# Values ahead of the projection and gate halves in each attention slot

## What was changed

In TensorE's list, the values of a slot come directly behind the scores of the slot two ahead, and the projection and gate halves of the slot come behind the values. The lists of the other engines stay as they are.

```diff
     for n, slot in enumerate(slots):
         if n + 2 < len(slots):
             scores(slots[n + 2].b)
+        values(slot.b)
         for u, half in slot.pieces:
             unit(u, half)
-        values(slot.b)
     mix(0)
```

## What the kernel has to compute

```python
proj = jnp.einsum('bsd,de->bse', h, w_in[l])
q, k, v, glu, gates = jnp.split(proj, SPLIT_POINTS, axis=-1)
q = apply_rope(q.reshape(B, S, N_HEADS, 2, HEAD_DIM), cos, sin)
k = apply_rope(k.reshape(B, S, N_HEADS, 2, HEAD_DIM), cos, sin)
...
for i in range(seq // Q_BLOCK):          # chunk_causal_diff_attention
    ...
    s = jnp.einsum('bhcqd,bhckd->bhcqk', qb, kb).astype(jnp.float32) * scale
    ...
    s = jnp.where(mask, s, neg)
    p = jax.nn.softmax(s, axis=-1)
    a = p[:, :, 0] - lam * p[:, :, 1]
    outs.append(jnp.einsum('bhqk,bhkv->bhqv', a.astype(v.dtype), v[:, :, :kend]))
...
g = jax.nn.sigmoid(gates + b_gate[l])
g_att, g_conv = jnp.split(g, 2, axis=-1)
mixed = jnp.einsum('bsd,de->bse', g_att * att + g_conv * conv, w_out[l])
```

## The kernel as it stood

| what | value |
|---|---|
| time, median of 3 runs | 1955.31 us (1952.19 to 1961.27) |
| profiled execution: its time | 1951.69 us |
| profiled execution: span of the slowest core | 1950.7 us (cores 1933.1 to 1950.7) |
| busy: PE, PEld, DVE, ACT, POOL | 1691.1, 1027.9, 925.4, 876.1, 446.3 us |
| scores, L751 | 4352 matmuls, 229.9 us |
| values, L770 | 4352 matmuls, 353.9 us |
| exponentials, L951 | 576, 599.1 us |
| masks, L1184 | 128, 59.6 us |
| chain that ended last | PE 75%, DVE 8%, DMA 6%, issue 5%, ACT 3% |

### One profiled run, no edit

How to read it: one execution, slowest core, us unless ns; L and a number is a source line. 1 busy time by engine, 2 the same in 40 slices (tenths; PEclk the granted TensorE clock), 3 DMA queues, 4 the chain that set the end, 5 groups by cost and what they waited for, 6 DMA issues and landing times.

```text
span 1950.7 us, 42619 instructions; the slowest of 8 cores (1933.1 to 1950.7 us)
## 1 busy us (share of the span) xinstructions
PE 1691.1 (87%) x15488; PEld 1027.9 (53%) x15488; DVE 925.4 (47%) x2445; ACT 876.1 (45%) x1047; POOL 446.3 (23%) x960
## 2 busy tenths in 40 slices
PE   3478954439999999999999999998959999999998
PEld 1255533215676766666666666665524444444443
DVE  1475322203555556465555646553354547175344
ACT  0021242431577766766667666666823123041120
POOL 3022221413334333343333433231000000000000
PEclk9789977779999999999999999999979999999999
DMA  9965444621426223441432412027144555655552
GB/s 149 187 159 160 136 124 122 101 65 28 55 40 87 41 43 66 61 77 32 77 56 37 77 18 32 18 35 157 21 132 151 173 172 163 183 198 145 168 183 83
DMA packets 161275, 195.74 MB, mean 100 GB/s; under 512 B 124080, under 2 KB 137904, under 8 KB 150192
## 3 DMA queue, kind: packets, MB, share of 16 engines
q1 hardware_dynamic: 137536, 130.39, 25.8%
q0 software_dynamic: 23536, 62.63, 16.9%
HBM read 189.54 MB, written 45.09 MB: 120 GB/s over the span
## 4 chain that ended last, share of the span: by engine, by line
PE 75%; DVE 8%; DMA 6%; issue 5%; ACT 3%; SPq 2%; POOL 1%; DVEq 0%; ACTq 0%; POOLq 0%
PE P L727 15%; PE P L770 12%; PE P L832 11%; PE P L863 10%; PE P L751 9%; PE P L731 6%; PE P L647 3%; PE P L695 2%; PE P L793 2%; PE P L664 2%; ACT cm L913 2%; PE P L852 1%; SPq L359 1%; DVE Wm L1072 1%; DMA xo_bf<-xoT 1%
## 5 line engine op out<-in xcount | busy, mean ns | idle before, releaser
L951 ACT ACTIVATE PT<-P,cst 128x1024 bf16<-128x1024 f32 (+1 forms) x576 | 599.1, 1066 | 151.2 <-PE P L751 145.9
L770 PE MATMUL P<-VX,PT 128*128 128x129 bf16 x4352 | 353.9, 222 | 23.5 <-DVE PT L1184 23.2
L770 PEld LDWEIGHTS P<-VX,PT 128*128 128x128 bf16 x4352 | 293.8, 99 | 91.0 <-issue 37.2
L751 PE MATMUL P<-KQ 64*128 64x128 bf16 x4352 | 229.9, 220 | 15.0 <-ACT PT L951 7.7
L1174 DVE CAST VX<-P 128x128 bf16<-128x128 f32 x256 | 74.5, 291 | 281.3 <-PE P L727 281.2
L727 PE MATMUL P<-wqkv,xo_bf 128*128 128x384 bf16 x1024 | 206.4, 329 | 0.0
L547 POOL TENSOR_TENSOR kq<-ra,rb 128x64 bf16<-128x64 f32 (+1 forms) x256 | 103.8, 405 | 426.7 <-DVE rb L1178 426.3
L1002 ACT ACTIVATE hr<-P,cst 128x512 f32<-128x512 f32 x128 | 86.4, 685 | 208.0 <-PE P L832 206.5
L751 PEld LDWEIGHTS P<-KQ 64*128 64x128 bf16 x4352 | 130.5, 95 | 80.4 <-issue 22.8
L727 PE MATMUL P<-wqkv,xn_bf 128*128 128x256 bf16 x1024 | 152.0, 276 | 0.0
L832 PE MATMUL P<-h1T,W 128*128 128x512 bf16 x608 | 134.1, 382 | 16.2 <-DMA h1T<-h1b 16.2
(11 more groups left out here) (117 smaller groups left out, 1958.6 us busy)
## 6 DMA issues: line engine op xcount, KB each, us to landing
W<-wfb SPq DMA_DIRECT2D x39, 1024.0 KB, 5.9
Wb<-wfb SPq DMA_DIRECT2D x25, 1024.0 KB, 6.1
wfb<-w_ff POOLq DMA_DIRECT2D x16, 1024.0 KB, 8.4
wd<-Wm SPq DMA_DIRECT2D x8, 1280.0 KB, 5.6
Wm<-wd SPq DMA_DIRECT2D x8, 1280.0 KB, 7.1
xo<-xown POOLq DMA_DIRECT2D x16, 512.0 KB, 4.6
y<-h POOLq DMA_DIRECT2D x16, 512.0 KB, 3.4
wqkv<-w_qkv POOLq DMA_DIRECT2D x8, 768.0 KB, 7.5
```

The lines of the kernel that those rows point to most:

```text
L751: mm = pe.matmul(P8[:, 2 * b.buf + c, i * 128:(i + 1) * 128], KQ[64 * c:64 * c + 64, key_block(sl), :], KQ[64 * c:64 * c + 64, 3 * b.j + 1 ...
L770: mm = pe.matmul(P8[:, 4 + b.jj % 2, c * 129:(c + 1) * 129], pt[:, c, i * 128:(i + 1) * 128], k.VX[b.h % 2][:, sl, 0:129], start=(b.first ...
L951: ac.activation(out=k.PT[b.n % 3][:, :, 0:n], in_=P8[:, 2 * b.buf:2 * b.buf + 2, 0:n], func=AF.Exp, bias=cst[:, 0:1], scale=0.125).then_in ...
```

## Forecast, written ahead of the run

TensorE, running its list in order with little idle time, was taken as the limit. Terms of 28, 7 and 13 us made 48 us, taken as 40 us for overlap, giving 1995 us, range 1970 to 2022 us.

## Timing with the edit

Slower: a run takes 3.1% more time than it did.

| what | before | after |
|---|---|---|
| time, median | 1955.17 us of 4 runs (1952.19 to 1961.27) | 2051.66 us of 4 runs (2016.71 to 2127.66) |
| ratio after / before | | 1.0312, 95% interval 1.0270 to 1.0354 |
| profiled execution: time, span | 1951.69, 1950.7 us | 2016.71, 2015.7 us |
| busy PE, DVE, ACT | 1691.1, 925.4, 876.1 us | 1699.8, 929.1, 872.9 us |

Two of the four runs after (2086.24 and 2127.66 us) were disturbed, with whole dies at a lower clock, and the ratio leaves them out; the other two took 2016.71 and 2017.08 us. The change costs about 3.1%, some 61 us.

What follows compares the result with a forecast made beforehand.

Steps and rivals of the forecast that it cites:

- The masked slots behind a finished projection: About four masked slots in each of seven heads: values wait about 1.0 us for a mask behind VectorE's rotation, 28 us.
- The head starts: Where rotations, differences and masks queue on VectorE, a half that overlapped with the wait loses its cover: 1 us per head, 7 us.
- The gates: Gate halves end 0.63 us later, ScalarE's tanh precedes the next exponential: 64 units at 0.2 us beyond the slack, 13 us.
- The deduction for overlap: Over the summed terms: some of the 48 us overlaps, so 40 us was taken.
- The way to the other side: Earlier values release the score and probability chain earlier; 24 us of waits halve, giving 1943 us; faster by over 0.5%: chance 0.05.

## Looking back

### Why the prediction was right, and what it left out

The prediction was 1995 us with a range of 1970 to 2022 us, slower; the changed kernel took 2016.71 and 2017.08 us. Direction and mechanism were right; the size was 40 us against some 61 us, 5 us inside the upper end of the range.

**The main cause** is that in slots with a mask the projection halves (four accumulating steps each) no longer stand between the scores and the values, so TensorE waits for a mask that VectorE reaches late. The values' waits for the mask rose from 23.2 to 62.7 us. With the values first in the 128 masked slots alone the kernel was already 1.93% slower, against 3.12% for the whole change; with the mask put ahead of the rotation in VectorE's list, and TensorE's list as changed, it was 1.88% slower and mask waits were down to 30.1 us. One slot in the trace after shows how: the projection half behind the values needs nothing from that mask, and yet TensorE, which goes through its list in order, started it only at 976.65 us, after the values had waited 1.20 us (to 976.42). The Trainium skill says in "Trainium Architecture — The Big Picture", under "What this means for kernel authors", that a matmul does not block a copy on VectorE unless a semaphore stands between them; the trace agrees: VectorE's copy at 974.99 ran beside the scores (974.82 to 975.23), and the values, which a semaphore ties to the mask, waited for it.

**The masked slots behind a finished projection** were priced at 28 slots of about 1.0 us, 28 us: the rotation of that projection stands ahead of the mask in VectorE's list. Sorted by the slot lists, the waits in the trace rose there from 4.9 to 30.3 us (all 28 slots wait, 1.1 us on average): 25.4 us. This step held. It had been worked out from a single place in the trace before, by putting TensorE's entries there into the new order.

**The head starts**, where rotations, differences and masks queue on VectorE, were priced at 7 us. In the fourth query block of each head the waits rose from 8.3 to 16.7 us, 8.4 us; the other masked slots added 5.6 us. This held in kind and was small by half.

**The gates**, whose tanh on ScalarE now comes later and holds back an exponential, were priced at 64 units of 0.2 us, 13 us. The scores' waits for the exponential rose by 11.8 us. With the gate halves ahead of the values again, they fell to 7.5 us and the ratio from 1.0312 to 1.0258. That the sum came out is luck: in heads 1 to 6, 36 of the 48 gate units cost no wait and 12 cost 0.58 us each, and head 7 gave the other 4.8 us.

**The deduction for overlap** was wrong. The terms summed to 48 us and 8 us were taken off because some of them might overlap. The new waits sum to 51.3 us (39.5 and 11.8), and next to nothing of them was given back: TensorE was busy for 96% of this stage before, so there was little idle time to take them up. Head 2, with the clock at 1.00 throughout, shows it: it took 123.0 us, before 115.7 us; its waits were 9.9 us, before 2.9 us. Waits explain 7.0 of the 7.3 us.

**The clock** was not in the sum. Before, the granted clock was 1.00 through heads 1 to 6 (counted from 0), on all eight cores. After, it fell to 0.5 (1.2 of 2.4 GHz) for 3.4 or 6.8 us in 38 of these 48 heads, behind the waits at the head's start. A head without such a spell took 123.2 us on average, with 3.4 us of it 124.3 us, with 6.8 us 125.5 us. With the values first in the unmasked slots alone the stalls at the head starts stayed much as before, and so did the clock, 1.00 through heads 1 to 6. The Trainium skill's "TensorE: Matmul & The Clock Gate", Part 1, has two clock rates, 1.2 and 2.4 GHz, chosen by how busy TensorE has been of late; the trace agrees with two levels, 0.5 and 1.0, and with the lower one behind stalls.

So the sum closes. Heads 1 to 6 of the slowest core grew from 695.4 to 748.5 us, by 53.1 us: the waits there rose by 39.2 us (18.3 to 57.5 us), and TensorE's busy time rose by 11.8 us (675.3 to 687.1 us) with 27.3 us at clock 0.5 in place of none. Heads 0 and 7 also had spells at 0.5 before the change. Over the whole stage the slowest core spent 37.5 us at 0.5, before 23.0 us; at half speed, as an estimate, the extra 14.5 us lose about 7.3 us, and with the 51.3 us of waits that makes 58.6 us, where the stage grew by 59.2 us. This clock share is the least that the trace supports: the two slowest cores are different ones, and the one before had the most time at 0.5 of the eight (10.2 to 23.0 us before, 37.5 to 53.8 us after). Waits are the larger part in every reading.

**The way to the other side**, that earlier values would release the chain earlier and win 12 us, found nothing: no values in an unmasked slot had waited before, in 448 slots, so there was nothing to release. With projection halves behind the values only in unmasked slots and gates ahead, the kernel was still 0.63% slower.

### What to carry to other kernels

On an engine that works through its list in order and is nearly always busy, independent work between a producer's step and its consumer is cover for another engine's latency; before moving it, look up which entry of the other engine's list stands ahead of the one that is waited for, at every such place. Price each uncovered wait at its full length: where the waiting engine has no slack, as here, there is no overlap to deduct, and stalls that gather may also cost clock. If the order must change, change the list of the engine that is waited for too; here that one move returned 1.2 of the 3.1%.

### What the runs showed of the hardware that was not expected

The clock fell behind waits that are short one by one, in heads 1 to 6 none longer than 2.6 us. Ahead of the spell at 868.5 us TensorE had waited 1.41 and 0.87 us, and ahead of that at 878.8 us 0.35 and 2.29 us. Such waits did not bring it down each time: head 2 on the same core began with waits of 1.41, 0.66, 1.09 and 2.29 us and ran at 1.00 throughout; it is one of 10 such among the 48 heads 1 to 6 on the eight cores. What decides between the two is not shown. Every spell in these heads began within 13 us of the head's start; the single waits of 0.6 to 1.2 us later in the heads, as that at 976.42 us, brought none.
